# Search rounds cut in pieces of two instead of four, and the scores of block 2 given to fewer matmul groups, in phase 1 of a sparse-attention layer

## The chip, the cores and the metric

One core of a Trainium2 chip runs the whole program. The metric is device time in microseconds; of several runs the median counts. The engines are PE (TensorE, matmuls), DVE (VectorE), ACT (ScalarE), POOL (GpSimd) and SP (SyncE, which only issues DMAs here). Each runs its own instructions in order; semaphores hold them together.

## The reference, cut to what matters

One layer with two branches, for 2048 prompt tokens and 32 sample tokens (which have 1024 cached positions before them):

```
h    = rmsnorm(x) * g_pre
u_a, gate_a, q, k, v, qi, ki, wi, gate_b = split(h @ w_in)      # 1024 x 2600
# pool branch: trailing mean over 2/4/8/16 rows minus u, a 128x128 linear per group, a scale per channel
# indexer: 8 small heads of 32
score = sum_h wi[:, h] * relu(qi[:, h] @ ki.T)  * INDEX_SCALE   # queries x keys, chunk-causal
sel   = top_k(score, min(256, keys // 4))
# attention over the selected keys with a relative-position bias, 8 heads of 64, 2 kv heads
out   = concat(y_a * silu(gate_a), y_b * silu(gate_b)) @ w_out
y     = x + rmsnorm(out) * g_post
```

The kernel doesn't sort. For each query it halves an interval 26 times, counting the scores at or above the middle, until it has the value that separates 256 keys from the rest, and makes a mask of 0 and -1e30 from it. The change lies in how these rounds and the scores are placed.

## The kernel before, in words

A **tile** is 128 tokens: tiles 0 to 15 are the prompt, tile 16 the sample. The program has two phases with a barrier between. Phase 1 (line 409) does the projections, the pool branch and the scores of all tiles, and the searches of tiles 2 to 5 (`EARLY`, line 71). Phase 2 (line 1217) does the attention and the later searches. The change touches phase 1 only.

**The list of steps.** `phase1_steps` (line 91) makes one list, and every engine walks it and does its part of each step, in the order of the list. So the list is a schedule written out in advance, with no times in it. Tiles go in blocks: block 0 is tiles 0 to 3, block 1 is 4 to 7, block 2 is 8 to 11, block 3 is 12 and 13, block 4 is 14 to 16. The steps:

- `H t`: PE turns the normalised rows of tile t into `hT` (8 transposes, drained by ACT, L815). All tiles of a block come at its start.
- `TM t`: k, v, qi, ki, wi of tile t, two groups of 8 fp32 matmuls, 256 and 296 columns wide. ACT drains them (L831), DVE splits them (L1057 to L1112, `split_done`).
- `GB`, `Q`, `GA`, `U` with (block, g): 8 fp32 matmuls each over all tokens of the block (512 columns in blocks 0 to 2, 256 in block 3, 288 in block 4). A fp32 matmul shows as two records in the trace. A tile of blocks 0 to 2 has one each of GB, Q, GA, U between its TM and the next. In block 3 a tile has eight such groups, in block 4 three, three and ten. GB and GA share one PSUM bank: ACT makes tanh (L866), DVE the product (L1145), which signals `fg_free`, and only then may PE begin the next GB or GA. A Q is drained by ACT (L839) and DVE (L1152).
- `TR t`: three sets of transposes for tile t after its split. `CK`, `CD`: cached keys. `PD`, `PL`: pool branch. `N t`: the norm of x for a later tile (a square on ACT, some 15 small DVE instructions, L1069). `WG`: weights scaled.
- `I t h c`: one **piece** of the scores, head h, up to 1024 keys: PE writes `wide` (one or two matmuls, L949), ACT takes the relu (L907), DVE multiplies by `wi` and adds into `S` (L1180 for head 0, L1183 for the others); after head 7 comes a maximum (L1189) and a few small ones. `wide` and `relu` have two buffers each: PE may begin piece k when the relu of piece k-2 is done (`fi_free`), ACT may begin the relu of k when DVE has used that of k-2 (`relu_used`). A tile of up to 8 x 128 keys has 8 pieces, a later one 16, first the eight 1024 keys wide, then the eight for the rest of the keys.
- `SL t`, `SP t first last`, `SM t`: the search of tile t. SP (the engine) loads the scores into `Se` (line 688), DVE does the rounds first to last (`halve`, line 336: per round a compare and count over all keys at L345, then two one-column instructions, L349 and L352), then `choose` (L370 to L383) makes the mask (L1167), which is stored. The load of the next tile waits for that mask (`m_ready`).

**Where pieces go.** The pieces of tile t wait in `pending` and are dealt out while tile t+1 is projected, between the matmuls of a group (`contract`, line 926). `taking` (line 165) says which groups of the tile take a share; TM always does. In blocks 0 and 1 only Q does; from block 2 on all of them do, so that a tile's 16 pieces come in five portions of 4, 3, 3, 3, 3.

**Where the search goes.** `seek` puts one entry of the search ahead of each TM and each group that is not a Q: 4 a tile in blocks 1 and 2, 7 in block 3. With 7 entries `SP` for a tile (rounds in fours, the last has two) plus `SL` and `SM`, the four searches begin at TM.4 and are over at U.2.3, the last group of block 2. Blocks 3 and 4 have none.

Of the kernel before, what the change touches and what calls it, by code (L numbers as in the profile page):

```python
# [63 lines left out]
ALL_ROUNDS = 26  # L64
# [4 lines left out]


EARLY = range(TOPK // P, 6)
SEARCH_PIECES = [(r, min(r + 4, ALL_ROUNDS)) for r in range(0, ALL_ROUNDS, 4)]
BLOCKS = [(0, 4), (4, 4), (8, 4), (12, 2), (14, 3)]
SHARES = {4: [4, 4, 4, 4], 2: [8, 8], 3: [3, 3, 10]}

# [15 lines left out]
def phase1_steps():  # L91
# [5 lines left out]
    def scale(n):  # L97
        while unscaled and n:
            steps.append(("WG", *unscaled.pop(0)))
            n -= 1  # L100
# [5 lines left out]
    def spread(k):  # L106
        for _ in range(min(k, len(pending))):
            steps.append(pending.pop(0))

    def project(step, left):  # L110
        k = -(-len(pending) // left) if left > 0 else 0
        pieces = [pending.pop(0) for _ in range(min(k, len(pending), 2 * DC if step[0] == "TM" else DC))]
        aside = [short.pop(0) for _ in range(min(len(short), 2))]
        for i, piece in enumerate(aside):
            pieces.insert((i + 1) * (len(pieces) + len(aside) - i) // (len(aside) + 1) if pieces else i, piece)
        inside[step] = pieces
        steps.extend(pieces)
        steps.append(step)

    def seek():  # L120

        if seeking:
            steps.append(seeking.pop(0))
            if steps[-1][0] == "SM" and seeking:
                steps.append(seeking.pop(0))
# [3 lines left out]
    def pool_part():  # L129

        while windows:
            steps.append(("PD", *windows[0]))
            short.append(("PL", *windows.pop(0)))

    def transposes(t):
        short.extend(("TR", t, part) for part in range(3))

    def settle():
        while short:
            steps.append(short.pop(0))  # L140

    def scores(t):
        return [("I", t, h, c) for c in range(len(score_chunks(t))) for h in range(NIH)] if t >= TOPK // P else []

    for b, (t0, nt) in enumerate(BLOCKS):
        last = b == len(BLOCKS) - 1
        ahead = [] if last else list(range(t0 + nt, t0 + nt + min(3, BLOCKS[b + 1][1])))
        todo = [(k, b, g) for k, g in (LAST_ORDER if last else FIRST_ORDER)]
        for i in range(nt):
            t = t0 + i  # L150
            if i == 0:
                for j in range(nt):
                    steps.append(("H", t0 + j))
                    if b == 0 and j == 0:
                        steps += [("N", 2), ("N", 3)]
                        project(("TM", 0), 0)
                    spread(1)
                    if j == 0 and nt == 4 and b:
                        steps.append(("N", t0 + 3))
                    if b == 0:  # L160
                        scale(1)
                if last:
                    steps.append(("HIST",))
            mine = [todo.pop(0) for _ in range(SHARES[nt][i])]
            taking = [b >= 2 or step[0] == "Q" for step in mine]
            if t == ST:
                taking[-2:] = [False, False]
            if t:
                seek()
                project(("TM", t), 1 + sum(taking))  # L170
                pool_part()
            cached = 0 <= t - 4 < PAST // P
            for j, step in enumerate(mine):
                scale(2)
                if step[0] != "Q":
                    seek()
                project(step, sum(taking[j:]) if taking[j] else 0)
                pool_part()
                if step[0] == "U":
                    windows.append(step[1:])  # L180
                if step in (("GB", len(BLOCKS) - 1, 2), ("GB", len(BLOCKS) - 1, 3)):
                    steps.append(("NP", step[2] - 2))
                if j == 0:
                    transposes(t)
                    if cached:
                        steps.append(("CD", t - 4))
                    for _ in range(-(-len(ahead) // (nt - i))):
                        steps.append(("N", ahead.pop(0)))
                if j == 2:
                    if cached:  # L190
                        short.append(("CK", t - 4))
                    if last:
                        settle()
                        spread(100)
                        pending += scores(t)
            if not last:
                settle()
                spread(100)
                pending += scores(t)
            if t - 1 in EARLY:  # L200
                seeking.append(("SL", t - 1))
                seeking += [("SP", t - 1, *piece) for piece in SEARCH_PIECES]
                seeking.append(("SM", t - 1))
                if len(seeking) == len(SEARCH_PIECES) + 2:
                    steps.append(seeking.pop(0))
# [203 lines left out]
def phase1(nc, A, sb, sem, identf, identb, onesb, k2, home, loaded, unit, xs, first_q, banks, wide, q_dram, gb_dram, ma_dram,  # L409
           s_dram, m_dram, g_dram, k_dram):  # L410
    steps, inside = phase1_steps()
    in_projection = {piece for pieces in inside.values() for piece in pieces}
    fa, fg, fd, fi = number(steps)
# [1414 lines left out]
```

How the kernel before makes its waits and increments, by code:

```python
def inverse_root(dve, done, n, ms, y, tmp, ss, scale):  # L284
    dve.tensor_scalar(ms, ss, scale, EPS, ALU.mult, ALU.add).then_inc(done, 1)
    n += 1
    dve.wait_ge(done, n)
    dve.tensor_scalar(y.bitcast(I32), ms.bitcast(I32), -0.5, MAGIC, ALU.mult, ALU.add).then_inc(done, 1)
    n += 1
    for _ in range(3):
        dve.wait_ge(done, n)
        dve.tensor_tensor(tmp, y, ms, ALU.mult).then_inc(done, 1)
        n += 1
        dve.wait_ge(done, n)
        dve.scalar_tensor_tensor(tmp, tmp, -0.5, y, ALU.mult, ALU.mult).then_inc(done, 1)
        n += 1
        dve.wait_ge(done, n)
        dve.scalar_tensor_tensor(y, tmp, 1.5, y, ALU.add, ALU.mult).then_inc(done, 1)
        n += 1
    dve.wait_ge(done, n)
    return n
# [23 lines left out]
def recentre(dve, done, n, B, scores):  # L326
    m = len(scores)
    dve.wait_ge(done, n)
    for i, s in enumerate(scores):
        dve.tensor_scalar(s, s, B.cand[:, i:i + 1], None, ALU.subtract).then_inc(done, 1)
    dve.wait_ge(done, n + m)
    dve.memset(B.cand[:, 0:m], 0.0).then_inc(done, 1)
    return n + m + 1
# [2 lines left out]
def halve(dve, done, n, B, scores, first, last):  # L336
    m = len(scores)
    for r in range(first, last):
        if r == ZOOM_AT:
            n = recentre(dve, done, n, B, scores)
        dve.wait_ge(done, n)
        for i, s in enumerate(scores):
            dve.tensor_scalar((B.above, B.reach)[i][:, 0:s.shape[1]], s, B.cand[:, i:i + 1], None,
                              ALU.is_ge, ALU.add, accum_out=B.cnt[:, i:i + 1]).then_inc(done, 1)
```

## Time and profile before

| | |
|---|---|
| median of 3 runs | 1679.46 us (1677.57 to 1680.52) |
| the profiled execution | 1679.46 us, of which 1677.7 us are the span of its instructions |
| phase 1, to the last matmul of it | about 760 us |
| PE, DVE, ACT, POOL busy over the span | 93%, 72%, 53%, 28% |
| mean granted TensorE clock | 0.974 of full |

The span runs from the first instruction to the last; 1.8 us lie outside it. A share over the whole span mixes two phases that differ, so what follows is read by windows that begin and end where PE changes from one block to the next: block 1 from about 181 us, block 2 from 341, block 3 from 529, block 4 from 621.

### The profile page before, as it was taken

What the parts mean: (1) busy time and instruction counts of PE and PEld (TensorE: products, weight loads), DVE (VectorE), ACT (ScalarE), POOL (GpSimd) and SP (SyncE); (2) the same over time, 40 slices, a digit from 0 to 9 for tenths busy, and PEclk for the clock granted to TensorE, in tenths of its full rate; (3) what the DMA queues carried; (4) which work ended last, traced back from release to release, by engine and by line L of the source; (5) the groups of instructions that cost most, each with busy time, mean ns of one, the idle gap of its engine ahead of it and who ended that gap; (6) DMA issues with size and microseconds to landing.
All of it is one profiled execution on the core that took longest, in us unless ns stands there. A gap on an engine that the chain in (4) does not pass through costs nothing.

```text
span 1677.7 us, 17799 instructions
## 1 busy us (share of the span) xinstructions
PE 1556.8 (93%) x5191; PEld 869.7 (52%) x5191; DVE 1214.6 (72%) x2940; ACT 892.7 (53%) x1684; POOL 474.5 (28%) x384
## 2 busy tenths in 40 slices
PE   7999899989999999896988898999999999999996
PEld 4555555555555887663444444444444444455552
DVE  5412578779897566675469999999998999985322
ACT  3112333343334455451498988898988776523331
POOL 0111211121113132303343443434323342322241
PEclk9999999989999999987998999999999999999999
DMA  9322322221112111078324211221220220201011
GB/s 366 74 42 49 80 61 71 56 82 40 61 42 70 48 50 37 35 222 253 81 63 120 80 50 57 59 85 39 61 76 26 52 63 1 63 25 26 32 34 49
DMA packets 91979, 120.76 MB, mean 72 GB/s; under 512 B 17150, under 2 KB 63806, under 8 KB 91499
## 3 DMA queue, kind: packets, MB, share of 16 engines
q1 hardware_dynamic: 90506, 115.44, 22.1%
q10 hardware_dynamic: 1376, 4.19, 2.2%
q8 instruction: 42, 0.69, 0.2%
q14 instruction: 55, 0.44, 0.1%
HBM read 76.06 MB, written 43.54 MB: 71 GB/s over the span
## 4 chain that ended last, share of the span: by engine, by line
PE 23%; DVE 18%; ACT 6%; issue 5%; POOL 2%; POOLq 0%; DVEq 0%; ACTq 0%
PE wide L1648 7%; PE wide L1633 7%; DVE above L345 6%; DVE max_junk L1711 3%; ACT act_junk L1542 2%; PE bank L1613 2%; PE bank L1614 2%; PE bank L1615 2%; PE bank L1618 2%; POOL E L1501 1%; PE bank L1599 1%; DVE den L1727 1%; ACT E L1576 1%; DVE reach L383 1%; DVE S L379 1%
## 5 line engine op out<-in xcount | busy, mean ns | idle before, releaser
L931 PE MATMUL bank<-hT,home 128*128 128x512 f32 (+2 forms) x1280 | 486.1, 516 | 5.1 <-DVE sga L1145 2.4
L1501 POOL TENSOR_TENSOR E<-E,home 128x512 f32<-128x512 f32 (+1 forms) x174 | 251.9, 1452 | 446.8 <-ACT E L1576 446.7
L931 PEld LDWEIGHTS bank<-hT,home 128*128 128x128 f32 x1280 | 234.8, 191 | 165.1 <-issue 144.0
L1576 ACT ACTIVATE E<-bank 128x512 f32<-128x512 f32 (+1 forms) x290 | 165.5, 571 | 245.1 <-PE bank L1618 243.3
L1633 PE MATMUL wide<-E,home 128*128 128x512 f32 x544 | 285.1, 606 | 9.9 <-POOL E L1501 9.7
L907 ACT ACTIVATE relu<-wide 128x1024 f32<-128x1024 f32 (+7 forms) x192 | 153.9, 802 | 216.7 <-PE wide L949 154.5
L1183 DVE SCALAR_TENSOR_TENSOR S<-relu,wi,S 128x1024 f32<-128x1024 f32 (+7 forms) x168 | 173.7, 1034 | 100.1 <-ACT relu L907 92.6
L1711 DVE CUSTOM_DVE_ANT_0 max_junk<-bank,mask 128x512 bf16<-128x512 f32 (+3 forms) x230 | 136.9, 615 | 69.2 <-PE bank L1599 54.6
L1648 PE MATMUL wide<-home 128*128 128x512 f32 x272 | 142.2, 614 | 23.2 <-ACT osb L1568 23.0
L1542 ACT ACTIVATE act_junk<-S,minus_cand 128x1152 bf16<-128x1152 f32 (+5 forms) x105 | 155.4, 1480 | 1.5
L949 PE MATMUL wide<-kiT,qiT 96*128 96x512 f32 (+3 forms) x304 | 139.4, 527 | 6.6 <-ACT relu L907 6.5
L931 PE MATMUL bank<-home,hT 128*128 128x296 f32 (+1 forms) x544 | 141.0, 405 | 2.5 <-ACT hT L815 2.5
L1648 PE MATMUL wide<-home,yT 128*128 128x512 f32 x272 | 135.8, 593 | 0.0
L1633 PEld LDWEIGHTS wide<-E,home 128*128 128x128 f32 x544 | 104.4, 194 | 55.6 <-POOL E L1501 17.6
L744 POOL TENSOR_TENSOR win<-U 128x512 f32<-128x512 f32 (+11 forms) x20 | 22.6, 1129 | 347.9 <-ACT U L851 347.9
L931 PEld LDWEIGHTS bank<-home,hT 128*128 128x128 f32 x544 | 104.7, 195 | 30.6 <-ACT hT L815 4.4
L345 DVE TENSOR_SCALAR_CACHE_REDUCE above<-S,search 128x1152 bf16<-128x1152 f32 (+5 forms) x70 | 118.6, 1694 | 0.5
L1615 PE MATMUL bank<-identb,mask 128*128 128x512 bf16 (+1 forms) x290 | 112.8, 389 | 0.0
L1613 PE MATMUL bank<-first_q,k 128*128 128x512 f32 x182 | 107.5, 591 | 5.0 <-issue 2.9
L1618 PE MATMUL bank<-shift,onesb 128*128 128x512 bf16 (+1 forms) x290 | 109.6, 378 | 0.0
L1599 PE MATMUL bank<-k,first_q 128*128 128x512 f32 (+3 forms) x145 | 91.5, 656 | 14.6 <-DVE mxp L1711 9.8
L1711 DVE CUSTOM_DVE_ANT_0 max_junk<-wide,mask 128x512 bf16<-128x512 f32 (+3 forms) x114 | 65.4, 574 | 38.9 <-PE wide L1599 21.4
(204 smaller groups left out, 2392.2 us busy)
## 6 DMA issues: line engine op xcount, KB each, us to landing
xs<-x_prompt SPq DMA_DIRECT2D x16, 512.0 KB, 4.5
home<-w_in SPq DMA_DIRECT2D x16, 512.0 KB, 12.8
xr<-x_prompt SPq DMA_DIRECT2D x16, 512.0 KB, 4.2
y_prompt<-osb SPq DMA_DIRECT2D x16, 512.0 KB, 2.9
first_q<-q_high_scratch SPq DMA_DIRECT2D x24, 256.0 KB, 5.0
s_scratch<-S SPq DMA_DIRECT2D x11, 512.0 KB, 2.7
first_q<-q_low_scratch SPq DMA_DIRECT2D x18, 256.0 KB, 4.2
gb<-gb_scratch SPq DMA_DIRECT2D x17, 256.0 KB, 5.3
```

What stands on the lines that cost most here:

```text
L345: dve.tensor_scalar((B.above, B.reach)[i][:, 0:s.shape[1]], s, B.cand[:, i:i + 1], None, ALU.is_ge, ALU.add, accum_out=B.cnt[:, i:i + 1]). ...
L907: act.activation(relu[:, k % 2, 0:b - a], wide[k % 2][:, 0:b - a], ACT.Relu)\
L931: mm = pe.matmul(out, stationary(c), moving(c), start=(c == 0), stop=(c == DC - 1))
L1183: dve.scalar_tensor_tensor(row, relu[:, k % 2, 0:b - a], w, row, ALU.mult, ALU.add)\
L1501: pool.tensor_tensor(E[:, k % 4, :, 0:n], E[:, k % 4, :, 0:n], EB[:, kv * GRP:(kv + 1) * GRP, off:off + n], ALU.mult)\
L1542: act.activation(act_junk[:, 0:w], S[sslot(u)][:, 0:w], ACT.Sign, bias=minus_cand[:, u % 2:u % 2 + 1], accum_out=act_sum[:])\
L1576: act.activation(E[:, k % 4, :, 0:n], banks[2 + k % 2][:, 0:GRP * n].rearrange("p (j n) -> p j n", j=GRP), ACT.Exp).then_inc(fl_free, 1)
L1615: pe.matmul(bank, mask[:, t % 3, kt * P:(kt + 1) * P], identb[:, 0:n].rearrange("p (a n) -> p a n", a=1).broadcast_to([P, GRP, n]), start= ...
L1618: pe.matmul(bank, onesb[:], shift[:, t % 2, kv * GRP:(kv + 1) * GRP, 0:n], start=False, stop=True)\
L1633: pe.matmul(wide[0][:, kv * 512:kv * 512 + GRP * n].rearrange("p (j n) -> p j n", j=GRP), values[:, kt, kv:kv + 2, :].rearrange("p a d -> ...
L1648: mm = pe.matmul(wide[1][:, 0:512], stat, wout[:, c, i * 512:(i + 1) * 512], start=(c == 0), stop=(c == DC - 1))
L1711: dve.tensor_tensor_reduce(junk[:, k % 2, 0:b - a], max_banks[k % 3][:, 0:b - a], mask[:, t % 3, a:b], 1.0, LEAST, ALU.add, ALU.max, mxp[: ...
```

## The change

```diff
@@ -69,7 +69,7 @@
 EARLY = range(TOPK // P, 6)
-SEARCH_PIECES = [(r, min(r + 4, ALL_ROUNDS)) for r in range(0, ALL_ROUNDS, 4)]
+SEARCH_PIECES = [(r, r + 2) for r in range(0, ALL_ROUNDS, 2)]
 BLOCKS = [(0, 4), (4, 4), (8, 4), (12, 2), (14, 3)]
@@ -162,7 +162,7 @@
             mine = [todo.pop(0) for _ in range(SHARES[nt][i])]
-            taking = [b >= 2 or step[0] == "Q" for step in mine]
+            taking = [last or step[0] == "Q" for step in mine]
             if t == ST:
                 taking[-2:] = [False, False]
```

The first edit makes 13 entries `SP` of two rounds out of 7 of up to four; `seek` still places one at a time. The second makes blocks 2 and 3 deal their pieces like blocks 0 and 1, to TM and the Q groups; `last` is true in block 4 only. No instruction is added or removed: the same ones come in another order.

## Rows read from the trace of the kernel before

**Rows 1.** The page: the span, busy time of the engines, DVE in 40 slices of 42 us

```profile
span 1677.7 us, 17799 instructions
...
PE 1556.8 (93%) x5191; PEld 869.7 (52%) x5191; DVE 1214.6 (72%) x2940; ACT 892.7 (53%) x1684; POOL 474.5 (28%) x384
...
DVE  5412578779897566675469999999998999985322
```

**Rows 2.** Busy time by window: length, PE, PEld, DVE, ACT, POOL, clock, DMA share, GB/s

```profile
216.00:341.00 125.00, 125.00 (x397) 69.48 (x396) 97.18 (x299) 39.87 (x76) 20.57 (x18) 1.00 0.25 58
...
354.50:529.10 174.60, 169.69 (x529) 94.53 (x529) 157.60 (x406) 62.08 (x116) 20.64 (x19) 0.98 0.15 50
...
533.40:621.00 87.60, 86.36 (x402) 73.39 (x403) 49.48 (x108) 38.69 (x70) 25.31 (x26) 1.00 0.16 52
621.00:627.00 6.00, 4.96 (x36) 3.72 (x34) 4.47 (x10) 5.79 (x11) 4.81 (x6) 1.00 0.14 55
627.00:690.00 63.00, 58.93 (x269) 47.62 (x270) 46.00 (x71) 36.26 (x57) 19.08 (x18) 1.00 0.12 45
...
533.40:705.00 171.60, 164.26 (x764) 135.39 (x765) 107.07 (x202) 87.35 (x147) 51.64 (x52) 1.00 0.13 45
```

**Rows 3.** What PE waited for, 0 to 880 us: total, times, longest

```profile
PE wide L949 <- ACT relu L907: 6.5, 9, 2.7
...
PE bank L961 <- ACT kiT L881: 3.6, 4, 1.2
```

**Rows 4.** Timeline of PE at the end of a late search piece, in block 2

```profile
495.91 0.73 PE L949 MATMUL wide<-kiT,qiT 96*128 96x512 f32 x2 [2.66 <-ACT relu L907]
496.48 3.39 PE L931 MATMUL bank<-hT,home 128*128 128x512 f32 x4
...
500.35 1.88 PE L931 MATMUL bank<-hT,home 128*128 128x512 f32 x4
```

**Rows 5.** Timeline of DVE: successive rounds, over 640 keys and over 768

```profile
357.50 0.88 DVE L345 TENSOR_SCALAR_CACHE_REDUCE above<-Se,search 128x640 bf16<-128x640 f32 x1
...
358.81 0.88 DVE L345 TENSOR_SCALAR_CACHE_REDUCE above<-Se,search 128x640 bf16<-128x640 f32 x1
```

```profile
478.85 1.01 DVE L345 TENSOR_SCALAR_CACHE_REDUCE above<-Se,search 128x768 bf16<-128x768 f32 x1
...
480.29 1.01 DVE L345 TENSOR_SCALAR_CACHE_REDUCE above<-Se,search 128x768 bf16<-128x768 f32 x1
```

**Rows 6.** First and last instruction of `SM 3` (512 keys), and a first scaling after a load

```profile
335.31 0.15 DVE L370 TENSOR_SCALAR search<-search 128x1 f32<-128x1 f32 x1
...
339.17 0.29 DVE L1167 TENSOR_SCALAR reach<-reach 128x512 bf16<-128x512 bf16 x1
```

```profile
L321 DVE TENSOR_SCALAR Se<-Se,unit 128x512 f32<-128x512 f32 x1 | 1.1, 1141 | 3.4 <-DMA Se<-s_scratch 3.4
```

**Rows 7.** Pieces 1024 wide: three in a row on DVE, one on ACT, the maximum

```profile
494.85 4.07 DVE L1183 SCALAR_TENSOR_TENSOR S<-relu,wi,S 128x1024 f32<-128x1024 f32 x3
...
496.23 1.02 ACT L907 ACTIVATE relu<-wide 128x1024 f32<-128x1024 f32 x1 [0.38 <-DVE S L1183]
```

```profile
L1189 DVE TENSOR_REDUCE peak<-S 128x1 f32<-128x1024 f32 x4 | 4.9, 1220 | 0.1
```

**Rows 8.** Timeline of PE: 16 records 256 columns wide, and a piece between them

```profile
561.53 3.62 PE L931 MATMUL bank<-hT,home 128*128 128x256 f32 x16
...
606.22 0.65 PE L949 MATMUL wide<-kiT,qiT 96*128 96x512 f32 x2
606.70 1.51 PE L931 MATMUL bank<-hT,home 128*128 128x256 f32 x6
```

**Rows 9.** Timeline of PE in the eight pieces in a row of block 4; the 42 us around them

```profile
716.15 0.73 PE L949 MATMUL wide<-kiT,qiT 96*128 96x512 f32 x2 [0.17 <-ACT relu L907]
...
718.59 1.22 PE L949 MATMUL wide<-kiT,qiT 96*128 96x512 f32 x2 [0.48 <-ACT relu L907]
```

```profile
714.00:756.00 42.00, 39.16 (x149) 28.07 (x148) 31.80 (x50) 22.13 (x32) 0.79 (x1) 0.88 0.75 229
```

## The prediction

> **What bounds the kernel now.** I read the page first [rows 1]: PE is busy 93% of the span, DVE 72%, so time can come only from holes in PE or from making new ones. The line of DVE by slices shows where the two meet: from slice 8 to 12 (336 to 546 us, block 2) DVE is at 7 to 9 tenths while blocks 3 and 4 (slices 12 to 17) stand at 5 to 7. Then I took windows by block [rows 2]. In block 1 PE has no hole at all (125.0 busy of 125.0 us), with DVE at 97.2. In block 2 DVE works 157.6 of 174.6 us and PE loses 4.9. In block 3 PE is full again (86.4 of 87.6) and DVE has only 49.5 us of work; from 621 to 690 it has 4.5 + 46.0 = 50.5 of 69. Last the waits of PE: 6.5 us for a relu and 3.6 us for `kiT` in the whole stretch up to 880 us [rows 3]. The longest, 2.66 us, sits behind a search entry in block 2 [rows 4]: DVE was in rounds, the relu buffers stayed full. After it four matmul records took 3.39 us where four take 1.88 soon after, 1.5 us more: the clock had fallen from its upper level (2.4 GHz) to its lower (1.2).
>
> So phase 1 is PE's, with a little lost in block 2 to a busy DVE. Phase 2 has the same instructions in the same order and I carry it over unchanged.
>
> **The change part by part.** I walked the list of steps in both forms; what follows is its order.
>
> *Moved: the searches.* 13 entries for a tile instead of 7 at the same number of places. Before, everything ends in block 2. After: tile 2's rounds end ahead of U.1.2 and its SM stands ahead of GB.1.3; tile 3's rounds go on to GA.2.2, and its SM stands ahead of U.2.2; tile 4's rounds 0 to 10 come by TM.12, its other 16 and SM.4 inside block 3; tile 5's 26 rounds run from GA.3.2 to TM.16, and SM.5 stands after TM.16, ahead of U.4.3. Together with the DMAs: SM's store and SL's load move along in SP's queue, which waits there for `m_ready`. Behind it stand stores of q, gates and scores that are not needed for a tile's length, and the early loads for phase 2 stand at GB.4.0, after SM.5 too, some 50 us before phase 2 begins. I cost them at nothing; what hides them is that distance.
>
> *Block 2 gains.* It loses 26 rounds of tile 4 and 26 of tile 5 less the ones it gets from tiles 3 and 4 (20 rounds of tile 3 and 10 of tile 4). A round takes 1.31 us over 640 keys and 1.44 over 768 [rows 5]; for 512 I go on by the same step, an estimate of 1.18. Out: 34 + 37 + two SMs of about 5; in: 24 + 13 + one SM of 4. DVE falls from 157.6 to about 115 of 174.6. The holes of block 2 can then close: 2.66 + 1.5 of [rows 4], some 1 to 1.5 us of other relu waits and about 1 us of `kiT` waits [rows 3], 6 to 7 us in all. I take **-6**; bounds 0 (the new portions make as much again) and -7.
>
> *Pieces in fewer portions.* In block 2, 8 pieces 1024 wide go into TM and the 8 narrow ones into Q. A group of eight matmuls 256 wide is 16 records and some 3.4 us [rows 8]; TM is two such, one a little wider, about 7.4. With 8 x 0.48 for the pieces (606.70 - 606.22) that is 11.2, a piece every 1.4 us; DVE takes 4.07 / 3 = 1.36 and ACT 1.02 [rows 7]. It keeps step if it is free when TM begins, and with two rounds instead of four ahead of it, it is: the U group between GA and TM has 512 columns, twice the 3.4 us, and DVE has GA's product and two pairs of rounds in that time, some 6 us. PE can be four pieces ahead of DVE, so being late by 2 us costs nothing. Price 0; if DVE were late by 3 us more, up to 3 us a tile, +12.
>
> *Blocks 3 and 4 pay.* From TM.12 at 533.4 to the transposes of tile 16 at 705 PE needs 171.6 us and DVE works 107.1 [rows 2]. Added there (from SP.4.8.10 to SM.5):
>
> - tile 4: 18 rounds x 1.31 = 23.6, SM.4: SM.3 took 339.17 + 0.29 - 335.31 = 4.15 for 512 keys [rows 6], so about 5 for 640
> - tile 5: 26 x 1.44 = 37.4, SM.5 about 5.9
> - scaling and recentring, four passes, about 2
>
> Sum 74, so DVE has 107 + 74 = **181 us of work in a stretch of 171.6**. It overflows by 9.5. It has holes too: after SM.4 the load of tile 5 can only start then, and nothing useful stands before its first round but GA's product: 3.4 us as in [rows 6]. Where PE or ACT must first deliver, I get another 6 us by walking (PE group 3.4 us [rows 8], relu 1.0, piece 1.36, pair of rounds 2.6 or 2.9).
>
> One place of the walk as a sample. SM.4 begins about when PE ends GA.3.2 (0). SM.4 to 5.0, GA's product to 5.4; PE does U.3.2 to 3.4 and must wait for that product before GB.3.3: 2.0 lost. GB to 8.9. DVE: load at 8.4, scaled 9.4, two pairs of rounds to 15.2, GB's product 15.6. Q.3.3 has five pieces; four fit in the buffers, the fifth waits for the first to be used (16.5) and for a relu (17.2), where PE stands since 13.5: 3.7 lost. What is late next is Q's product, then GA.3.3's. I find such holes in Q.3.0 (2 to 3), Q.3.2, GB.3.3, Q.3.3, GA.4.0, GA.4.1, U.4.2 (1 to 3 each) and at GA.4.3 behind SM.5 (5, of which 2 replace a wait that GB.4.0 has now). Block 3 is longer by 11, block 4 by 8. Sum 9.5 + 3.4 + 6 = **+19**. From below: DVE fills every hole and PE is ahead by four pieces (about 5) at the end: 9.5 - 5 = +4. From above: half of DVE's 64.5 us of present idleness cannot be filled: 9.5 + 32 = +41; the walk is nearer the low end.
>
> *Clock.* Each hole of 2.5 us or more may cost 1.5 as in [rows 4], but most come while PE waits for DVE anyway, so a slower PE is hidden: **+2**, bounds 0 and the rival below.
>
> Sum: 1677.7 - 6 + 0 + 19 + 2 = 1692.7 span, with the 1.8 us outside it 1694.5. The profiled execution is the median run, so nothing is added. I say **1694**.
>
> **The rivals.**
>
> 1. *DVE overflows, but only that.* Pairs of rounds are short enough to fit all of DVE's gaps, so blocks 3 and 4 pay +4 and block 2 gives 6: 1679.5 - 2 = 1678, no change. For it: DVE idles 38% of the stretch in small gaps. Against: DVE's order is fixed, a round never moves into a gap that opens elsewhere.
> 2. *Faster.* The work in blocks 3 and 4 is hidden (PE has the four-piece lead again and again, and DVE's wait rows turn into work, cost below 2) and block 2 gives its 7: 1674. This decides if DVE's added work there is under about 64, so that the sum stays under 171; by rows it is 74. It would need rounds a seventh cheaper.
> 3. *The clock.* In block 4's eight pieces in a row PE waits only 0.17 to 0.49 us each time, and yet the pair of matmuls goes from 0.73 to 1.22 us: the lower level; that slice had a mean of 0.88 [rows 9]. If blocks 3 and 4 ran like that, their 164 us of PE work would take 22 more, part of it in the same holes: +35 with the rest, 1714. Against it: block 2 with its holes still had 0.98 [rows 2]. The Trainium skill, "TensorE: Matmul & The Clock Gate", section "A second HAM failure mode: psum-queue depth-cycling", says that a PE which idles briefly between groups, as it goes round its PSUM banks, sees its clock swing between the two levels and loses throughput; by that rule this case is the one to expect, and [rows 9] agree with it while the 0.98 of block 2 does not.
> 4. *The portions.* DVE comes late to TM and block 2 loses up to 12 instead of gaining: 1679.5 + 12 + 21 = 1712.
>
> **How the numbers follow.** Forecast 0.60 (own range 1687 to 1702), rival 1 0.12, rival 2 0.12, rival 3 0.10, rival 4 0.06. What a measurement can tell from no change is about 0.2%, 3.4 us. Faster is rival 2; same is rival 1 less the part of it on either side (0.10); slower is the rest, 0.78. The range leaves out rival 2 and half of rivals 3 and 4: 1677 to 1711.
>
> **What would show it.** Windows: block 2 shorter by some 6 us with DVE near 115 and the 2.66 us wait gone; block 3 near 98 us instead of 87.6 and DVE at 9 tenths or more from there to GA.4.3; new PE waits at L949 and L961 for relu and `kiT` and at L931 for `sga`, 20 us or so in sum; rounds of L345 up to about 715 us. Wrong would be: block 3 as long as before (rival 1 or 2), a granted clock under 0.95 in blocks 3 and 4 (rival 3), relu waits in the TM groups of block 2 (rival 4), or a different phase 2, which would be none of my steps.

## The result: 1.8% slower, and the profile after

| | before | changed |
|---|---|---|
| median | 1679.99 us (4 runs, 1677.57 to 1682.79) | 1711.28 us (4 runs, 1708.82 to 1714.02) |
| ratio | | 1.0184, 95% interval 1.0164 to 1.0204 |
| span of the profiled execution | 1677.7 us | 1708.0 us |

The forecast was 1694 with a range up to 1711; the direction was right, the loss is 31 us instead of 15, a little outside the range.

The page of the changed kernel (same lines as [rows 1]; the last is TensorE's granted clock by slices):

```profile
span 1708.0 us, 17799 instructions
...
PE 1571.0 (92%) x5191; PEld 877.6 (51%) x5191; DVE 1212.5 (71%) x2940; ACT 893.6 (52%) x1684; POOL 473.1 (28%) x384
...
DVE  5412555557767878875549999999998999985422
PEclk9999999989999989988899999999999999999999
```

DVE's work is the same to 2 us; it has left slices 5 to 11 and stands in 13 to 16. PE is busy 14 us *longer* with the same number of instructions. That is the first thing to see: the same matmuls took more time where the granted clock was low.

Where the time lies is seen by cutting the trace where PE begins the transposes (`H`) of a block. For all kernels of this study, in us:

| | block 1 | block 2 | block 3 | block 4, to phase 2 | span |
|---|---|---|---|---|---|
| before | 172.9 | 188.1 | 91.9 | 143.8 | 1677.7 |
| changed | 172.5 | 186.1 | 110.5 | 158.1 | 1708.0 |
| first edit alone | 173.4 | 180.4 | 105.4 | 158.8 | 1698.2 |
| second edit alone | 173.4 | 208.0 | 96.1 | 147.9 | 1701.3 |
| changed, quarter counts | 173.3 | 183.4 | 103.6 | 154.0 | 1693.9 |
| changed, waits filled | 173.3 | 185.1 | 105.2 | 154.6 | 1694.4 |
| changed, entries of three | 172.5 | 189.1 | 112.9 | 145.4 | 1700.5 |
| changed, one norm later | 173.4 | 186.5 | 108.3 | 156.6 | 1704.9 |
| changed, block 3 spread | 174.1 | 186.8 | 104.1 | 158.2 | 1699.2 |
| before, entries of five | 173.1 | 192.4 | 91.9 | 146.8 | 1680.3 |
| before, entries of seven | 189.4 | 190.5 | 91.9 | 145.7 | 1700.5 |
| before, warm transposes | 171.2 | 185.9 | 91.9 | 145.6 | 1675.0 |
| before, entries 5, 5, 4, 3 | 173.9 | 180.7 | 91.9 | 145.5 | 1671.2 |
| both of the last two | 171.2 | 178.4 | 91.9 | 146.8 | 1668.2 |

A warning on how far this reads: block 4 has the same order of steps in the kernel before and in seven others of the table, and it measures 143.8 to 147.9, so differences of 2 us there mean nothing. Block 3 repeats much better: 91.9 in all six kernels that have it as before the change. Phase 2, which is the same in all, takes 908.1 to 908.3 us in four of the traces (second edit alone, waits filled, block 3 spread, entries of five) and 911.3 to 913.0 in the others, so a span can differ by 4 us for a reason outside phase 1. It takes 912.9 us before (1677.7 - 764.8) and 912.4 after (1708.0 - 795.65), so the whole loss is in phase 1: block 2 gives 2, block 3 costs 18.6, block 4 costs 14.3 by its cell and about 12 against the middle of the eight kernels.

The windows of the changed kernel that answer to [rows 2] (the first four: block 2, block 3, the transposes of block 4, and from there to the first gate group after U.4.3), and for the last one its match of the kernel before:

```profile
354.10:527.10 173.00, 169.23 (x530) 95.44 (x530) 119.58 (x312) 63.57 (x116) 23.13 (x19) 0.98 0.15 51
...
531.30:637.20 105.90, 94.23 (x401) 77.78 (x402) 90.69 (x231) 39.47 (x70) 23.52 (x26) 0.92 0.14 47
637.20:643.50 6.30, 5.32 (x38) 4.00 (x36) 3.19 (x6) 5.52 (x10) 4.80 (x6) 1.00 0.00 0
...
643.50:739.10 95.60, 80.97 (x337) 61.48 (x338) 85.24 (x171) 43.90 (x71) 23.81 (x24) 0.94 0.09 33
```

```profile
627.00:709.40 82.40, 74.94 (x338) 59.65 (x338) 55.49 (x87) 44.79 (x71) 25.67 (x24) 1.00 0.10 36
```

Two losses can be told apart in each. *Idleness* of PE: in block 3 it was 87.6 - 86.4 = 1.2 us and is 105.9 - 94.2 = 11.7; in block 4 it was 7.5 and is 14.6. Together +17.6. *Slower matmuls*: PE's busy time in block 3 went from 86.4 to 94.2 us and in block 4 from 74.9 to 81.0, together +13.9, with granted clocks of 0.92 and 0.94 where it was 1.00 (full speed is the upper level, 2.4 GHz; a mean below it says that part of the window ran at the lower, 1.2).

What PE waited for, in phase 1 and the first 100 us of phase 2 (compare [rows 3]):

```profile
PE wide L949 <- ACT relu L907: 23.4, 17, 4.3
...
PE bank L961 <- ACT kiTs L881: 3.0, 1, 3.0
PE bank L961 <- ACT kiT L881: 2.8, 3, 1.5
```

The waits for a relu are 23.4 us instead of 6.5. Here are four of the five longest, those of block 3 with the matmuls behind them, from PE's timeline (the fifth, of 2.46 us, is in block 4); `[...]` is the idleness before the row:

```profile
489.20 0.91 PE L949 MATMUL wide<-kiT,qiT 96*128 96x512 f32 x2 [2.61 <-ACT relu L907]
...
556.51 0.80 PE L949 MATMUL wide<-kiT,qiT 96*128 96x512 f32 x1 [4.29 <-ACT relu L907]
557.11 5.67 PE L931 MATMUL bank<-hT,home 128*128 128x256 f32 x16
...
604.25 0.56 PE L949 MATMUL wide<-kiT,qiT 96*128 96x512 f32 x2 [2.16 <-ACT relu L907]
604.65 5.36 PE L931 MATMUL bank<-hT,home 128*128 128x256 f32 x16
...
626.80 0.90 PE L949 MATMUL wide<-kiT,qiT 96*128 96x512 f32 x2 [3.99 <-ACT relu L907]
627.50 10.25 PE L931 MATMUL bank<-hT,home 128*128 128x256 f32 x34
```

The last three are the Q groups of block 3 (Q.3.0, Q.3.2, Q.3.3). Sixteen records take 5.67 and 5.36 us where they take 3.62 at the upper level [rows 8]: each wait is paid a second time by some 2 us.

And what DVE did while PE stood before 556.51 (all instructions of one kind between the rows left out):

```profile
546.06 0.87 DVE L345 TENSOR_SCALAR_CACHE_REDUCE above<-Se,search 128x640 bf16<-128x640 f32 x1
...
548.60 0.41 DVE L1145 SCALAR_TENSOR_TENSOR gst<-gst,bank 128x256 f32<-128x256 f32 x1
548.93 0.15 DVE L286 TENSOR_SCALAR small<-ss 128x1 f32<-128x1 f32 x1
...
554.49 1.28 DVE L1183 SCALAR_TENSOR_TENSOR S<-relu,wi,S 128x1024 f32<-128x1024 f32 x1
...
555.86 0.60 ACT L907 ACTIVATE relu<-wide 128x512 f32<-128x512 f32 x1 [5.43 <-DVE S L1183]
```

A pair of rounds, the gate's product, the norms of tiles 14 and 15 (548.93 to 554.49), then the first piece; ACT waited 5.43 us for it with both relu buffers full, and PE behind ACT.

### The profile page after: what moved, and what is told of

Its sections match the earlier page's. It is cut to its first block, busy times and chain, and to the rows that moved or that the text cites. A ratio compares the mean times of both kernels' runs of the same rounds, so it can differ in the third digit from the quotient of the medians.

```text
span 1708.0 us, 17799 instructions
## 1 busy us (share of the span) xinstructions
PE 1571.0 (92%) x5191; PEld 877.6 (51%) x5191; DVE 1212.5 (71%) x2940; ACT 893.6 (52%) x1684; POOL 473.1 (28%) x384
## 4 chain that ended last, share of the span: by engine, by line
PE 23%; DVE 17%; ACT 6%; issue 5%; POOL 2%; POOLq 0%; DVEq 0%; ACTq 0%
PE wide L1648 7%; PE wide L1633 7%; DVE above L345 6%; DVE max_junk L1711 3%; ACT act_junk L1542 2%; PE bank L1613 2%; PE bank L1614 2%; PE bank L1615 2%; PE bank L1618 2%; POOL E L1501 1%; PE bank L1599 1%; DVE den L1727 1%; ACT E L1576 1%; DVE reach L383 1%; DVE S L379 1%
## 5 line engine op out<-in xcount | busy, mean ns | idle before, releaser
L931 PEld LDWEIGHTS bank<-hT,home 128*128 128x128 f32 x1280 | 241.2, 195 | 173.3 <-issue 150.6
L949 PE MATMUL wide<-kiT,qiT 96*128 96x512 f32 (+3 forms) x304 | 136.4, 520 | 23.5 <-ACT relu L907 23.4
L931 PE MATMUL bank<-home,hT 128*128 128x296 f32 (+1 forms) x544 | 146.7, 410 | 2.5 <-ACT hT L815 2.5
L345 DVE TENSOR_SCALAR_CACHE_REDUCE above<-S,search 128x1152 bf16<-128x1152 f32 (+5 forms) x70 | 118.6, 1694 | 0.5
```

What stands on the lines that cost most here:

```text
L345: dve.tensor_scalar((B.above, B.reach)[i][:, 0:s.shape[1]], s, B.cand[:, i:i + 1], None, ALU.is_ge, ALU.add, accum_out=B.cnt[:, i:i + 1]). ...
L931: mm = pe.matmul(out, stationary(c), moving(c), start=(c == 0), stop=(c == DC - 1))
```

## The experiments

Theories were named as they came up. A: the loss goes with the DVE work moved into blocks 3 and 4. B: it goes with the portions.

**1. The first edit alone.**

```diff
-SEARCH_PIECES = [(r, min(r + 4, ALL_ROUNDS)) for r in range(0, ALL_ROUNDS, 4)]
+SEARCH_PIECES = [(r, r + 2) for r in range(0, ALL_ROUNDS, 2)]
```

> Only the first edit: search entries of two rounds, the pieces of the scores dealt out as before the change. Theory A (the cost is in where the search rounds fall: 44 of them and two SMs now stand in blocks 3 and 4, where VectorE then has more work than TensorE, and every hole it makes also drops TensorE's clock): nearly the whole loss is here, 1700 to 1712 us. Theory B (the cost is in the portions: five pieces in a Q group of block 3 overrun the two pairs of buffers): with portions of two it is 1680 to 1688.

Measured: 1699.69 us against 1680.38, ratio 1.0105 (1.0085 to 1.0125). Somewhat under two thirds of the loss, just below A's range. Block 2 gives 7.7 us, more than the forecast had; block 3 costs 13.5 and block 4 about 13 (158.8 against the middle of the eight). In block 3 the long waits are now for the gate's product, which DVE makes late, behind the two norms and a pair of rounds or behind SM.4:

```profile
558.56 4.95 PE L931 MATMUL bank<-hT,home 128*128 128x256 f32 x14 [3.94 <-DVE sga L1145]
...
607.68 3.75 PE L931 MATMUL bank<-hT,home 128*128 128x256 f32 x8 [4.03 <-DVE sga L1145]
```

**2. The second edit alone.**

```diff
-            taking = [b >= 2 or step[0] == "Q" for step in mine]
+            taking = [last or step[0] == "Q" for step in mine]
```

> Only the second edit: in blocks 2 and 3 the pieces go to TM and Q alone, the search stays in entries of four rounds and ends in block 2. Theory A: blocks 3 and 4 as before the change, block 2 somewhat worse because TM's eight pieces come behind two entries of four rounds: 1681 to 1690 us. Theory B: 1700 us or more.

Measured: 1706.48 us, ratio 1.0159 (1.0141 to 1.0176). A's number for this run was wrong, and by much, and B's holds: block 2 alone costs 20 us. Three waits of PE in TM groups there, each at TM's fifth or later piece, and the window of the block:

```profile
404.75 0.91 PE L949 MATMUL wide<-kiT,qiT 96*128 96x512 f32 x2 [3.02 <-ACT relu L907]
...
457.16 1.22 PE L949 MATMUL wide<-kiT,qiT 96*128 96x512 f32 x2 [5.70 <-ACT relu L907]
...
508.04 1.22 PE L949 MATMUL wide<-kiT,qiT 96*128 96x512 f32 x2 [3.95 <-ACT relu L907]
```

```profile
341.00:548.95 207.95, 185.30 (x569) 105.70 (x568) 167.05 (x429) 72.06 (x130) 28.29 (x26) 0.93 0.16 53
```

With entries of four rounds two of them (10.5 to 11.5 us) stand between GA's product and TM, against one U group on PE. So the two edits are not additive: 19.3 and 26.1 us alone, 31.3 together. The short entries pay for most of what the portions do in block 2, and the portions still cost 11.6 us on top of the first edit (1711.28 - 1699.69).

**3. The changed kernel with less work in each round.** Three quarters of the keys are left out of the counts (and of the recentring) in phase 1, so the masks of tiles 2 to 5 are others.

```diff
-                        n = halve(dve, dve_chain, n, B, [Se[:, 0:w]], first, last)
+                        n = halve(dve, dve_chain, n, B, [Se[:, 0:w // 4]], first, last)
```

> The changed kernel with every round of the phase 1 search counting over a quarter of the keys; three quarters of the keys are left out of the count, so the masks of tiles 2 to 5 are others. The order of all steps and their number stay. A round falls from 1.31 or 1.44 us to some 0.7, the 62 rounds and SMs in block 3 and 4 from 74 us to about 42, VectorE there from 177 to about 145 us of work. Theory A: the holes close, 1678 to 1688 us. Theory B, or any cost of the order alone: 1700 us or more.

Measured: 1695.04 us, ratio 1.0085 (1.0070 to 1.0100). 16 of the 31 us are back, neither theory's number. DVE is no longer full (79 us of work in block 3's 104), and yet block 3 is 12 us too long. The waits that stay, in PE's timeline:

```profile
553.42 0.80 PE L949 MATMUL wide<-kiT,qiT 96*128 96x512 f32 x1 [3.77 <-ACT relu L907]
...
610.41 4.55 PE L931 MATMUL bank<-hT,home 128*128 128x256 f32 x20 [1.94 <-DVE sga L1145]
...
718.42 0.64 PE L961 MATMUL bank<-identf,qs 128*96 128x128 f32 x4 [3.02 <-ACT kiTs L881]
```

They stand behind the two norms, behind SM.4 and behind SM.5: single stretches of DVE that this run did not shorten. So about half of the loss (15 of 31 us) is there although DVE is not full. The other half can't be put down to the amount of work alone: the run made each pair of rounds shorter too, so it does not tell less work from shorter stretches. It took 23 us of DVE's work out of blocks 3 and 4, and 7 of the 18 us of idleness that the change had added to PE there.

**4. The clock.** Matmuls with a zero weight, added into the PSUM group that is open, fill six of PE's waits.

```diff
+                FILL = {("I", 10, 4, 0): 14, ("I", 11, 3, 1): 24, ("I", 12, 2, 1): 12, ("I", 12, 7, 1): 22,
+                        ("I", 14, 0, 1): 14, ("TR", ST, 1): 16}
+                def fill(out, piece):
+                    for _ in range(FILL.get(tuple(piece), 0)):
+                        pe.wait_ge(zero_set, 1)
+                        pe.matmul(out[:, 0:2 * P].rearrange("p (a n) -> p a n", a=2), zerob[:],
+                                  identb[:].rearrange("p (a n) -> p a n", a=1).broadcast_to([P, 2, P]),
+                                  start=False, stop=False)
...
+                                fill(out, piece)
                                 if piece[0] == "I":
                                     score(*piece)
```

> The changed kernel with matmuls that add zeros (bf16, 256 columns) into the open PSUM group just ahead of the six longest waits of TensorE in phase 1: 14, 24, 12, 22, 14 and 16 of them, meant to fill waits of 2.6, 4.3, 2.2, 4.0, 2.5 and 3.0 us and no more. Theory C (the fall of the clock after each wait is paid in full; in blocks 3 and 4 TensorE's busy time grew by 14 us with the same work): the clock stays at its upper level and 8 to 12 us come back, 1699 to 1703 us. Theory D (as the prediction had it: a slower TensorE is hidden, since it waits for VectorE at the next place anyway): less than 3 us come back, and the waits that are left grow by what the matmuls save.

Measured: 1700.97 us, ratio 1.0122 (1.0089 to 1.0155), so 10.3 us come back: theory C. The size is rough: two of the four runs are at 1696 us and two at 1706. In the trace phase 1 is 9.5 us shorter than in the changed kernel (786.2 against 795.65). The place of 556.51 above, and block 3 as a window (the line numbers of this kernel are higher by 14):

```profile
551.31 2.78 PE L935 MATMUL bank<-identb,zerob 128*128 128x256 bf16 x24
555.75 0.50 PE L963 MATMUL wide<-kiT,qiT 96*128 96x512 f32 x1 [1.66 <-ACT relu L910]
556.09 3.62 PE L944 MATMUL bank<-hT,home 128*128 128x256 f32 x16
```

```profile
526.32:631.56 105.24, 97.11 (x481) 80.96 (x480) 89.61 (x222) 43.14 (x76) 24.84 (x27) 1.00 0.16 53
```

Counted from the start of the block, the score matmul starts when it did (29.4 us in both), but the sixteen records behind it take 3.62 us instead of 5.67, and the clock of block 3 is 1.00 instead of 0.92. Without the zero matmuls PE is busy 90.3 us there instead of 97.7, and the block is 5.3 us shorter, so most of what the matmuls save is time, and some comes back as idleness. PE did more work and was done sooner.

**5. Entries of three rounds, both edits.**

```diff
-SEARCH_PIECES = [(r, r + 2) for r in range(0, ALL_ROUNDS, 2)]
+SEARCH_PIECES = [(r, min(r + 3, ALL_ROUNDS)) for r in range(0, ALL_ROUNDS, 3)]
```

> Both edits, but entries of three rounds: 40 rounds stand in block 2, 20 in block 3 (with the mask step of tile 5 there) and none in block 4. Theory A (the loss goes with the VectorE work moved behind block 2, and each hole costs a fall of the clock too): block 4 as before the change, block 3 about 10 us longer, block 2 some 5 us longer since the portions now come behind entries of three rounds; 1692 to 1700 us. If the loss were in the number of search entries, 1708 to 1712.

Measured: 1701.89 us, ratio 1.0134 (1.0121 to 1.0147). That is 2 us above A's range. Block 4 is as before the change (145.4), as A has it. Block 3 is worse than in the changed kernel (112.9) with 20 rounds in it instead of 26, which A does not have; two waits make it up:

```profile
562.81 0.79 PE L949 MATMUL wide<-kiT,qiT 96*128 96x512 f32 x1 [7.63 <-ACT relu L907]
...
601.96 1.22 PE L949 MATMUL wide<-kiT,qiT 96*128 96x512 f32 x2 [5.37 <-ACT relu L907]
```

The first stands behind three rounds over 768 keys, the gate's product and the same two norms, 10.1 us of DVE without a piece (550.70 to 560.78), where the changed kernel had 8.4 (546.06 to 554.49) and waited 4.29; the second stands behind rounds and SM.5.

From here theory E: what makes a wait is one unbroken stretch of DVE between two uses of a piece, longer than the pieces PE can be ahead. Full DVE is not needed for it.

**6. One norm later.**

```diff
-                    for _ in range(-(-len(ahead) // (nt - i))):
+                    for _ in range(1 if b == 3 else -(-len(ahead) // (nt - i))):
                         steps.append(("N", ahead.pop(0)))
+                if b == 3 and i == 0 and j == 5:
+                    steps.append(("N", ahead.pop(0)))
```

> The changed kernel with one step elsewhere: the norm of tile 15 stands behind the second Q group of block 3 instead of next to the norm of tile 14 ahead of the first. Theory E (what makes a hole is a single stretch of VectorE that outlasts the four pieces by which TensorE can be ahead; two norms of 2.8 us each on top of a pair of rounds are such a stretch at the first Q group): the wait of 4.3 us there goes, with the half-clock stretch behind it, 4 to 7 us less, 1704 to 1707 us. Theory F (VectorE is simply full in block 3, 91 us of work in 106): the wait moves to a later place and the time stays within 2 us of the changed kernel.

Measured: 1706.32 us, ratio 1.0157 (1.0144 to 1.0170), 5 us less than the changed kernel, which was timed in another set of runs. In the traces block 3 is shorter by only 2.2. The pair of waits in Q.3.0 (1.10 and 4.29) has become one of 2.76, and one appears in the next TM:

```profile
554.47 0.50 PE L951 MATMUL wide<-kiT,qiT 96*128 96x512 f32 x1 [2.76 <-ACT relu L909]
...
588.99 0.72 PE L951 MATMUL wide<-kiT,qiT 96*128 96x512 f32 x2 [1.55 <-ACT relu L909]
```

These two are 1.1 us shorter than the pair, but over the whole block PE idles 13.8 us instead of 12.8: later waits have grown (2.67 for 2.16 in Q.3.2, and a new one of 1.94 for the gate's product). What made the block shorter is the clock, 0.97 instead of 0.92, with PE busy 94.5 us instead of 97.7. So E's number holds and its account only in part: the idleness moved on, as F has it, and the gain is in how much of the block ran at the lower clock level.

**7 and 8. Longer entries in the kernel before,** of five rounds and (in the same way) of seven.

```diff
-SEARCH_PIECES = [(r, min(r + 4, ALL_ROUNDS)) for r in range(0, ALL_ROUNDS, 4)]
+SEARCH_PIECES = [(r, min(r + 5, ALL_ROUNDS)) for r in range(0, ALL_ROUNDS, 5)]
```

> The kernel before with entries of five rounds (six a tile): 62 rounds in block 1, which has no hole in TensorE and VectorE at 78%, and 42 in block 2. Theory A: block 2 has ten rounds less, but each entry is 6.6 or 7.2 us long against a group of 6.8 us; about the same, 1676 to 1684 us.

Measured: 1683.00 us, ratio 1.0026 (1.0014 to 1.0037).

> The kernel before with entries of seven rounds (four a tile): 85 rounds in block 1 and 19 in block 2. Theory A by work alone: block 1 takes some 40 us more VectorE work into 45 us of idleness, block 2 is free and gives back its 6 us: 1672 to 1677. Theory E: an entry of 7 rounds is 7.7 to 9.2 us without a break, longer than a group of 6.8 us, so the product of the gate group comes late and TensorE waits at the next gate group or at the pieces: 1685 us or more.

Measured: 1700.54 us, ratio 1.0123 (1.0110 to 1.0137). With fives block 1 takes ten rounds more at no cost (173.1), and block 2 gets one wait of 4.61 us. With sevens block 1, which had no hole, has these (its end and the transposes of block 2):

```profile
332.61 3.75 PE L931 MATMUL bank<-hT,home 128*128 128x512 f32 x4 [11.18 <-ACT kq L831]
...
376.04 1.97 PE L1004 MATMUL bank<-identf,xs 128*128 128x128 f32 x8 [7.09 <-DVE xs L1069]
```

DVE's column says that it was busy 88% of that block:

```profile
173.00:362.40 189.40, 170.15 (x538) 95.25 (x538) 166.25 (x529) 55.35 (x108) 28.60 (x28) 0.95 0.27 66
```

That holds for the block as it came out; 166 us would have been 96% of its 172.9 us before, so a nearly full DVE is not ruled out as a part of the cause. What the timeline shows before 332.61 is two entries back to back, 14 rounds from 309.90 to 329.2 us, while ACT waited for a relu buffer:

```profile
330.01 0.92 ACT L907 ACTIVATE relu<-wide 128x896 f32<-128x896 f32 x1 [20.60 <-DVE S L1180]
```

E's number holds (1685 or more), and theory A by work alone (1672 to 1677) does not.

**9. Warm transposes.** The kernel before, with zero matmuls where PE waits for x at the start of blocks 1 and 2.

```diff
+                FILL = {6: 16, 7: 6, 10: 17, 11: 2}
+                def fill(t):
+                    for _ in range(FILL.get(t, 0)):
+                        pe.wait_ge(zero_set, 1)
+                        pe.wait_ge(fg_free, gates)
+                        pe.matmul(banks[2][:].rearrange("p (a n) -> p a n", a=4), zerob[:],
+                                  identb[:].rearrange("p (a n) -> p a n", a=1).broadcast_to([P, 4, P]),
+                                  start=True, stop=True)
...
                         i = norm_order[t]
+                        fill(t)
                         pe.wait_ge(h_ready, i + 1)
```

> The kernel before, with matmuls of a zero weight (bf16, 512 columns, 0.21 us each) into the gate bank, which nothing reads then, ahead of the third and fourth transposes at the start of blocks 1 and 2: 16 and 6, 17 and 2 of them, meant to fill the waits of 3.8 and 1.7 us and of 4.0 and 0.6 us there. Theory C (the fall of the clock after a wait is paid in full): the half-clock stretches behind these waits go, 3 to 5 us in each block; 1670 to 1675 us. Theory D (a slower TensorE is hidden): no change within 2 us.

Measured: 1678.03 us over 12 runs, ratio 0.9982 (0.9972 to 0.9992). A gain, but 2 us instead of 6 or more (in the trace blocks 1 and 2 are 3.9 us shorter, and block 4, with the same steps, 1.8 longer). The clock does stay up (1.00 in blocks 1 and 2, where it was 0.98 and 0.96), yet in block 2 the next transposes now wait 1.41 us for their own rows instead of 0.56, as theory D had it:

```profile
350.22 1.09 PE L1021 MATMUL bank<-identf,xs 128*128 128x128 f32 x8 [1.41 <-DVE xs L1086]
```

So a slow PE is hidden where its next job waits for something independent of it and soon, and is paid for the most part where it does not.

**10. Block 3 spread.** The changed kernel, with the pieces of block 3 over all groups again, as before the change; the second edit acts in block 2 alone.

```diff
-            taking = [last or step[0] == "Q" for step in mine]
+            taking = [b >= 3 or step[0] == "Q" for step in mine]
```

> The changed kernel, but from block 3 on the pieces go to every group, as before the change; block 2 keeps its two portions. If the portions cost what the runs so far say (5 us in block 2 and 5 in block 3, none in block 4): block 2 186 us as in the changed kernel, block 3 105 as with the first edit alone, the time 1704 to 1707 us.

Measured: 1702.05 us, ratio 1.0123 (1.0106 to 1.0139). The blocks come out as expected (186.8 and 104.1), the median 2 us below the range; in the trace phase 2 is one of the short ones (908.1 us). The wait of block 2 is there (2.62 us, at the TM group behind SM.3), those of block 3 are the ones of experiment 1:

```profile
490.85 0.73 PE L949 MATMUL wide<-kiT,qiT 96*128 96x512 f32 x2 [2.62 <-ACT relu L907]
...
565.68 4.56 PE L931 MATMUL bank<-hT,home 128*128 128x256 f32 x13 [3.94 <-DVE sga L1145]
```

**11. Entries that last equally long.** The kernel before; a round is cheaper for few keys, so tiles 2 and 3 take entries of five, tile 4 of four, tile 5 of three.

```diff
-                seeking += [("SP", t - 1, *piece) for piece in SEARCH_PIECES]
+                k = (5, 5, 4, 3)[t - 1 - EARLY[0]]
+                seeking += [("SP", t - 1, r, min(r + k, ALL_ROUNDS)) for r in range(0, ALL_ROUNDS, k)]
```

> The kernel before, with entries of 5, 5, 4 and 3 rounds for tiles 2, 3, 4 and 5, so that an entry lasts 4.8 to 5.9 us whatever the keys: 60 rounds in block 1, 44 in block 2, none later. Theory E (a hole comes where one VectorE stretch outlasts the pieces TensorE can be ahead): the wait of 2.7 us in block 2 shrinks and block 1 stays without a hole; 1672 to 1680 us. If the number of entries or the work in block 1 counts instead: 1683 us as with entries of five.

Measured: 1673.50 us, ratio 0.9952 (0.9935 to 0.9968). Faster than both kernels. Block 2, DVE still at 155 us of work:

```profile
341.81:522.47 180.66, 176.21 (x570) 101.41 (x569) 155.03 (x391) 71.88 (x130) 28.79 (x26) 0.97 0.18 59
```

It has lost only 9 us of DVE work against the kernel before, where the first edit alone took 41 out, and is as short (180.7 and 180.4). The closest comparison is the kernel with entries of five: its block 2 has 155.7 us of DVE work (42 rounds where this one has 44) and takes 192.4 us, with the wait of 4.61 us behind a stretch of five rounds, where this one has no wait for a relu. The places of SM.4 and of some entries differ between the two as well. What counted in block 2 was how the entries were cut and placed, not the amount of work.

**12. Both together:** the edit of experiment 11 and that of experiment 9 in one kernel.

```diff
+                k = (5, 5, 4, 3)[t - 1 - EARLY[0]]
...
+                FILL = {6: 16, 7: 6, 10: 17, 11: 2}
```

> Both things that made the kernel before faster, together: entries of 5, 5, 4 and 3 rounds and the zero matmuls ahead of the third and fourth transposes at the start of blocks 1 and 2. If they are independent, 6.6 + 2 us: 1669 to 1673 us.

Measured: 1670.25 us, ratio 0.9940 (0.9926 to 0.9954), the shortest of all. Next to experiment 11 the intervals overlap, so that the two gains add up is likely and not shown.

## Why the prediction was off: the terms one by one

*What bounds the kernel.* Right: phase 1 is PE's, phase 2 did not change (912.9 and 912.4 us).

*Block 2, -6.* Measured about -2 for the two edits together, -7.7 for the first alone. The working was right for the search (its own terms add up to 118 us of DVE work, not the 115 it states; measured 119.6); what it left out is in the next term.

*Portions, 0.* Missed. I costed the entries ahead of TM, but in one tile SM.3 and a load stand there too. DVE's row at that place says what it waited for:

```profile
482.60 0.93 DVE L321 TENSOR_SCALAR Se<-Se,unit 128x640 f32<-128x640 f32 x1 [4.13 <-DMA Se<-s_scratch]
```

I had that wait in block 3, by the same kind of row [rows 6], and not in block 2. The 2.61 us at 489.20 follow on it and the pair of rounds behind it. In all the portions cost 11.6 us on top of the first edit: by the table 5.7 in block 2 (3.8 of idleness, 1.9 of slower matmuls) and 5.1 in block 3 (2.0 and 3.1), nothing in block 4. Rival 4 had the right group, but priced it at up to 12 in block 2, and nothing for block 3. Its sign, a relu wait in a TM group of block 2, is there.

*Blocks 3 and 4, +19.* The size of the idleness was right, 17.6 us more, and so was the work: DVE has 179.1 us from 531.3 to 739.1. The way there was right only in part. The sum took DVE to be full but for 9.4 us, and it idles 28.7 in that stretch (207.8 us long), so "it overflows by 9.5" is not what happened; how much of the idleness comes from the amount of work and how much from single long stretches stays open, as experiment 3 changed both. That the two sizes meet is partly luck. The places were mostly right: waits in Q.3.0, Q.3.2, Q.3.3 (3.99, worked out as 3.7) and behind SM.5, where PE waited 3.01 us for `kiTs` and 1.93 at the next gate group; the 2.0 at GB.3.3 in the sample of the walk is not there.

*Clock, +2.* This is the term that failed most. Measured 13.9 us of longer busy time in the same matmuls. The prediction's reason, that most holes come while PE waits for DVE anyway, "so a slower PE is hidden", was wrong for most waits: the matmuls behind a wait of block 3 have no wait of their own (16 and 34 records in one piece in the rows above), so the half-clock stretch is simply added. Experiment 4 gives 10.3 us back by keeping the clock up (9.5 in phase 1 of its trace). Rival 3 had the clock as the cost, at 22 us and a chance of 0.10, and its sign (a clock under 0.95) is there with 0.92 and 0.94. But its mechanism is another: many short waits in a row, as in [rows 9]. The rule of the Trainium skill cited there ("TensorE: Matmul & The Clock Gate", "A second HAM failure mode: psum-queue depth-cycling"), on a PE that idles briefly between groups, is not what blocks 3 and 4 show: there the low stretches follow single waits of 1.8 to 4.3 us. The end of block 4, with the eight pieces in a row and their short waits, has the same mean clock in both kernels (before, then changed):

```profile
709.40:764.80 55.40, 48.09 (x189) 34.91 (x189) 34.59 (x54) 24.57 (x36) 0.99 (x3) 0.89 0.61 186
...
739.10:795.65 56.55, 48.61 (x188) 35.29 (x189) 34.58 (x54) 24.50 (x36) 0.83 (x2) 0.89 0.59 182
```

The sum by measured terms: -1.1 of idleness in block 2 (4.9 to 3.8 by the windows) with a half-clock stretch as before, +17.6, +13.9, together 30.4, against 30.3 us of the span. What these windows leave out cancels: the end of block 4 is 1.2 us longer, phase 2 and PE's busy time in block 2 are 0.6 and 0.5 shorter.

*Rivals 1 and 2* are refuted: the first edit alone costs 19 us, and 11 of the 18 us of added idleness are still there when DVE has 23 us less work in the two blocks (192 instead of 215).

*What stays open.* How the 10 us of experiment 4 split between the clock itself and luck in the timing of the waits was not tried; the runs of that kernel spread over 1696.0 to 1706.5. The 5 us in the median of experiment 6 against 3.1 in its span compare two sets of runs. Why phase 2 is 4 us shorter in some traces is not explained.

## What to carry to other kernels

Where an engine works in order and others are ahead of it by a fixed number of buffers, compare the longest unbroken stretch of foreign work between two uses of a buffer with that lead, and not the totals alone: 155 us of work left PE no wait for a relu in a block of 181 us with entries of nearly equal duration, and nearly the same work left one of 4.6 us in a block of 192 with entries of five rounds. When work is cut finer but has the same number of places, it ends later; look at what stands there. And price a TensorE wait like those of 2 to 4 us here at its length plus what the matmuls behind it lose at the lower clock level (some 2 us on 16 records of 256 columns), unless the next thing they wait for is late anyway.

## What was not expected of the hardware

A hole can be filled with useless matmuls for a gain: 24 of 256 columns took 2.78 us, and the 16 records after them 3.62 us instead of 5.67. In the transposes at the start of a block the same trick kept the clock up but gave 2 us only. And block 4 with the same order of steps differed by up to 4 us from kernel to kernel (143.8 to 147.9), with granted clocks of 0.94 to 0.96, while block 3, at 1.00, measured 91.9 in all six kernels that share its order.
